# Filler products on TensorE in the routing chain and in the last down matrix of a two-layer decoder with experts

**Trace summary.** The page is one execution under the profiler, slowest core; times in us unless marked ns, Lnnn a source line. Parts: engine busy times, 40 slices in busy tenths (PEclk is TensorE's granted clock), DMA queues, the critical chain, the costliest instruction groups (busy, mean ns, idle before and its releaser), DMA issues.

```text
span 1241.3 us, 12058 instructions
## 1 busy us (share of the span) xinstructions
PE 900.9 (73%) x5118; PEld 424.9 (34%) x5118; DVE 272.8 (22%) x433; ACT 120.1 (10%) x299; POOL 21.1 (2%) x27
## 2 busy tenths in 40 slices
PE   7999999864656557474669999886666565747556
PEld 6866555321212122121114455532121212313112
DVE  4446633201101020202022241321020202020202
ACT  1000020100000000000002132010000000001000
POOL 1000010000000000000000100000000000000000
PEclk9999998887878777777879999898687887878787
DMA  9794245999999999999999525499999999999996
GB/s 343 197 345 173 77 195 189 399 421 427 429 429 425 429 429 428 428 426 428 420 410 411 228 111 203 184 405 430 428 427 429 428 426 430 430 427 426 429 418 274
DMA packets 50479, 446.62 MB, mean 360 GB/s; under 512 B 4608, under 2 KB 6952, under 8 KB 25856
## 3 DMA queue, kind: packets, MB, share of 16 engines
q1 hardware_dynamic: 49456, 443.31, 86.2%
q0 software_dynamic: 976, 2.63, 1.3%
HBM read 443.29 MB, written 2.62 MB: 359 GB/s over the span
## 4 chain that ended last, share of the span: by engine, by line
PE 46%; DMA 45%; SPq 4%; DVE 2%; issue 1%; ACT 1%; POOLq 0%; POOL 0%; DVEq 0%
PE ps L1073 45%; DMA ring<-in_moe_w_in 28%; DMA ring<-in_moe_w_out 17%; SPq L396 2%; SPq L311 2%; PE ps L1076 1%; DVE work L958 1%; DMA xs<-in_x 0%; DVE work L965 0%; DVE work L970 0%; DVE xs L697 0%; DVE work L960 0%; DVE xs L1011 0%; DVE work L704 0%; DVE work L691 0%
## 5 line engine op out<-in xcount | busy, mean ns | idle before, releaser
L1073 PE MATMUL ps<-ring,work 128*32 128x512 f32 (+1 forms) x3456 | 627.5, 704 | 263.6 <-DMA ring<-in_moe_w_in 178.9
L1073 PEld LDWEIGHTS ps<-ring,work 128*32 128x32 f32 (+1 forms) x3456 | 199.4, 137 | 643.5 <-issue 636.2
L1073 PE MATMUL ps<-work 128*128 128x128 f32 (+5 forms) x1090 | 195.0, 351 | 10.0 <-DVE work L944 4.4
L1073 PEld LDWEIGHTS ps<-work 128*128 128x128 f32 (+2 forms) x1090 | 140.2, 196 | 76.8 <-issue 60.8
L956 DVE TENSOR_SCALAR work<-work 128x512 f32<-128x512 f32 x16 | 6.8, 427 | 695.2 <-ACT work L591 695.2
L1076 PE MATMUL ps<-first,work 128*128 128x128 f32 x184 | 31.0, 323 | 57.8 <-DVE work L965 50.1
L539 ACT ACTIVATE work<-ps,first 128x128 f32<-128x128 f32 x120 | 34.3, 368 | 279.8 <-PE ps L1073 279.8
L1073 PE MATMUL ps<-work,ring 128*128 128x256 f32 x256 | 55.8, 380 | 1.3 <-issue 1.3
L958 DVE RECIPROCAL work<-work 128x512 f32<-128x512 f32 x16 | 53.6, 3353 | 0.6
L1073 PEld LDWEIGHTS ps<-work,ring 128*128 128x128 f32 x256 | 48.5, 190 | 8.8 <-issue 2.3
L596 ACT COPY work<-ps 128x512 f32<-128x512 f32 x32 | 18.8, 586 | 331.5 <-PE ps L1073 331.5
(11 more groups left out here) (114 smaller groups left out, 244.8 us busy)
## 6 DMA issues: line engine op xcount, KB each, us to landing
ring<-in_moe_w_in SPq DMA_DIRECT2D x116, 2048.0 KB, 19.8
ring<-in_moe_w_out SPq DMA_DIRECT2D x48, 2048.0 KB, 22.7
ring<-in_moe_w_out SPq DMA_DIRECT2D x36, 512.0 KB, 13.9
ring<-in_moe_w_in SPq DMA_DIRECT2D x16, 1024.0 KB, 20.2
ring<-in_hg_w_in SPq DMA_DIRECT2D x7, 2048.0 KB, 20.9
work<-in_moe_w_out SPq DMA_DIRECT2D x4, 2048.0 KB, 9.9
ring<-in_w_kv SPq DMA_DIRECT2D x4, 2048.0 KB, 22.7
ring<-in_moe_w_out SPq DMA_DIRECT2D x4, 1536.0 KB, 10.8
```

Source lines behind the costliest of these rows:

```text
L1073: return pe.matmul(o, l, r, start=start, stop=stop)
```

**Timings so far.**

| what | value |
|---|---|
| median of three runs | 1242.9 us |
| the profiled execution, its own time | 1243.24 us |
| its span in the trace | 1241.3 us |
| TensorE busy (matmul) | 900.9 us, 73% |
| chain that ended last: TensorE | 46% |
| chain that ended last: DMA | 45% |
| granted clock of TensorE, 204 to 206 and 206 to 210 us (routing, first layer) | 0.50 |
| the same, 790 to 793 us (routing, second layer) | 1.00 |
| the same, 796 to 800 us | 0.50 |
| the same, 809 to 820 us | 0.84 |
| the same, 1221 to 1227 us (last down matrix, second layer) | 0.50 |
| the same, 1227 to 1231 us | 0.98 |
| DMA share, 1227 to 1231 and 1231 to 1235 us | 0.37 and 0.02 |

**Reference program.**

```python
def hier_moe(h, w_group, b_group, w_expert, b_expert, w_in, w_out):
    ...
    g_logits = (ht @ w_group).astype(jnp.float32) + b_group.astype(jnp.float32)
    ...
    top_p, top_i = lax.top_k(jax.nn.softmax(e_logits, axis=-1), EXPERT_TOPK)
    ...
    def expert_block(args):
        xb, e = args
        hu = xb @ w_in[e]
        return (jax.nn.silu(hu[:, :EXPERT_FF]) * hu[:, EXPERT_FF:]) @ w_out[e]
    ...

for layer in range(DEPTH):
    x = x + mixer(rms_norm(x, mix_norm[layer]))
    x = x + hier_moe(rms_norm(x, ffn_norm[layer]), ...)
```

**Modification.** A function `keep_busy(n, bank)` multiplies a matrix of ones with the identity n times and writes the 128 x 128 result to the last quarter of a PSUM bank, where nothing reads it. No call of it waits for or signals a semaphore. It is called five times per layer: with 3, 1, 7 and 4 products in the routing chain, and with 12 products behind each of the row blocks k = 0, 1 and 2 of the last quad's down matrix.

```diff
+            def keep_busy(n, bank):
+
+                for i in range(n):
+                    mm(ps[:, bank, 384:512], ones[:], ident)
+
             def out_and_router(layer, n, c, lhs):
...
                 mm(ps[:, 6, 0:E], before, asg[:, 0, :]).then_inc(pos_done, 1)
+                keep_busy(3, 4)
                 pe.wait_ge(x_added, 4 * layer + 4)
                 transposes(n + 1, 1, 2, xs)
                 mm(ps[:, 7, 0:E], ones[:], asg[:, 0, :], True, False)
+                keep_busy(1, 4)
                 router(layer, 1)
...
                 first_half(0)
+                keep_busy(7, 6)
                 pe.wait_ge(asg_ready, 2 * layer + 2)
                 mm(ps[:, 7, 0:E], before, asg[:, 1, :], False, True).then_inc(pos_done, 1)
+                keep_busy(4, 6)
                 pe.wait_ge(xn_ready, (4, 6)[layer])
                 pe.wait_ge(pick_ready, P0 + 1)
                 first_half(1).then_inc(gat_done, 1)
...
                             for k in range(KF - 1):
                                 pe.wait_ge(down_part_in[k], 16 * GRP * (layer + 1))
                                 for half in range(2):
                                     down(group(r), half, [k])
+                                keep_busy(12, 5)
```

**Estimate beforehand.** TensorE and the waits around it were taken to set the end where the change acts. 10.5 us lost at the layer ends less 3 us gained in the routing made 7.5 us more: 1250.4 us, 8 times in 10 between 1246 and 1254.5.

**Effect.** The edit hardly moved the run time (+0.45%).

| | time before, median | time with the change, median | ratio and its 95% interval |
|---|---|---|---|
| first timing (5 and 5 runs) | 1241.47 us | 1247.22 us (1246.2 to 1248.85) | 1.0045 (1.0026 to 1.0064) |
| second timing (19 and 8 runs) | 1244.01 us | 1248.23 us (1247.22 to 1250.42) | 1.0041 (1.0024 to 1.0058) |

The kernel became slower, by 4 to 6 us by the medians and 5 to 5.6 us by the ratios. The profiled execution took 1246.58 us, its span 1244.6 us: 3.3 us more than the span before.

What follows compares the result with a forecast made beforehand.

Steps and rivals of the forecast that it cites:

- The cost at the ends: Last down matrix of each layer: thirty-six fillers delay the fourth block; 6.5 us lost in second layer, 4 to 5 in first.
- The price of one filler: Each filler product on TensorE: 3.84 / 16 = 0.24 us at the full clock.
- The gain in the routing: Gather and first up products: a held clock gives back 3.1 us, put at 2 us per layer, 3 us in sum.
- The discount for a clock that falls anyway: Routing: less than 2 us gained per layer if the clock falls despite the fillers.
- The discount for VectorE's copies: Routing: VectorE's copies may then end last, so 2 us per layer instead of 3.1 us.
- A second fall of the clock: The 0.84 stretch behind each routing: 1.8 us more gained, counted only if the clock is held everywhere.
- the strongest way to the other side: Clock held everywhere: 3.1 plus 1.8 us per routing, last blocks at full clock, about 1240.3 us; chance of faster 0.06.

**Why the prediction was right, and which term was off.**

The direction and the range were right: 1250.4 us was forecast, 1246 to 1254.5 as the range, and the two timings gave 1247.2 and 1248.2 us. That the time came so near is partly luck. The gain was forecast at a third of what it was, so the net loss was put at 7.5 us where 4 to 6 were timed, and the 3.3 us by which the two profiles differ, added to the 1242.9 us from which the forecast started, make 1246.2 us, the lower edge of the range.

**The main cause.** Twelve fillers behind each of three row blocks keep TensorE busy for 3 x 2.9 = 8.7 us at the end of each layer, where only 2.1 to 2.2 us were idle. Nothing hides the rest there, since the fourth block is the next in program order: it starts when the last filler is done and no longer when its weights land. With the change the two ends took 5.3 and 5.5 us more. With these fillers alone the kernel took 9.9 us more than before (1253.55 against 1243.68 us); with the routing fillers alone it took 8.8 us less (1234.92 us). The loss is larger than the gain, and that is the result.

**The cost at the ends: right.** The step was: thirty-six fillers less the idle time delay the fourth block, and in the first layer a raised clock gives some back. Forecast were 6.5 us in the second layer and 4 to 5 us in the first, 10.5 in sum; the traces show 5.5 and 5.3, 10.8 in sum, so the sum is nearer than its two terms, which missed in opposite directions. The price of one filler, 0.24 us, was right too: twelve took 2.94 us. The second layer came out below its 6.5 because more of it ran at the higher clock than before: the transposes took 0.98 us instead of 1.54, and the first three blocks moved the path on by 6.85 us (3.13 + 1.86 + 1.86) instead of 7.39. In the first layer the fourth block and the combine gave back 1.65 us (7.21 to 5.56), as forecast, but the transposes fell under the low clock and took 1.54 us instead of 0.88.

**The gain in the routing: right in its mechanism, a third of its size.** The step was that a held clock gives back 3.1 us per layer in the gather and the first up products, of which "I put 2 us per layer, and less if the clock falls anyway: in sum 3 us gained". (By its own rows the gather's share is 3.75 - 1.92 = 1.8 us and not 1.9, and the 3.1 are 3.0.) Measured were 4.6 and 4.3 us on TensorE, 8.9 in sum, of which 1.2 us did not come through the second layer's loads. The second layer's 4.3 us are 1.65 from the gather, 1.16 from the first up products and 1.63 from the gather of the next quad, less 0.11 by which the four fillers overran their wait, where 0.3 was forecast. Three things made the difference:

- The discount for a clock that falls anyway was not needed. The granted clock was 1.00 in both stretches that had 0.50 before, in both layers.
- The discount for VectorE's copies, which might then end last, was not needed. In the first layer the copy behind the gather ended at 206.30 us, and TensorE was busy with other gathers until the up products at 206.45 us. In the second layer the up products started within 0.1 us of the end of the gathers.
- A second fall of the clock, at the gather of the next quad, stayed out of the main sum: its 32 records took 5.46 us before and 3.84 after, 1.6 us per layer. The prediction had it as 1.8 us, but only in the case that it named as the strongest way to the other side.

That the clock carries this gain is shown by leaving out the seven fillers ahead of the second position product while the other eight of the routing stay (and none at the ends): the clock fell to 0.50 again, the gather took 3.62 us in place of 1.95, the routing took 39.0 and 39.3 us as before (39.4 and 39.3), and the one run took 1244.65 us, nothing less than before, where all fifteen alone gave 1234.92 us. The Trainium skill, "TensorE: Matmul & The Clock Gate", in its part on the clock gate, has it that "the default state is throttled, and activity releases the throttle"; the trace agrees, with 1.00 beside the fillers and 0.50 without the seven.

**The strongest way to the other side: half of it happened.** The rival forecast was about 1240.3 us, a gain. It wanted the clock held everywhere, at a gain of 4.9 us per routing, and the ends at the full clock throughout. The routing part came nearly whole (4.6 and 4.3 us). The ends did not: the first row block took 3.2 us where the others took 1.92, with a granted clock of 0.57 from 1219 to 1223 us, because its fillers stand behind it, and the clock fell after an idle 4.48 us ahead of the transposes. But even at the full clock 8.7 us of fillers would not have fitted 2.1 us.

**What to carry to other kernels.**

Filler products are worth their time where TensorE waits for another engine anyway, fewer of them than the wait is long, and ahead of work that the lower clock would double: fifteen small products in the routing gave 4.3 to 4.6 us per layer, and without the seven that stood in the longest wait they gave nothing. Whether those seven would have been enough was not tried. In program order a filler is not filler any more once the wait behind it has ended, so count them against the idle time that the trace shows at that place: 2.1 us were idle, 8.7 us were put in. And time two such edits apart: here one was worth 8.8 us and hidden by the other's 9.9.

**What the runs showed of the hardware.**

- The clock fell without a long idle wait. Before the change, in the second layer, it was 1.00 at 790 to 793 us, and fell to 0.50 around an idle 1.82 us and an idle 0.70 us, with products of 32 and 36 columns about them. Filling the 1.82 us with seven products or leaving them out decided the fall in both layers (1.00 or 0.50 behind it). The Trainium skill, "TensorE: Matmul & The Clock Gate", in the section "HAM oscillation — how this bites in real kernels", puts such a fall down to waits for a DMA between bursts of products; here the wait was for VectorE and shorter.
- The place of the fall is not the same each time. In the first layer of the profile before, the clock was 0.86 from 199 to 200 us and 0.50 from 200 to 201, when the only waits just ahead had been 0.64 and 0.20 us; with the fillers at the ends alone, where the routing is the same program, it was still 1.00 there and fell only in the wait of 1.82 us that follows.
- The first fall brought a second. With 0.50 at 796 to 800 us before the change, the clock was up again in the first up products, and fell once more at the next quad's gather some 10 us later. In the three profiles without the hold this gather took 5.3 to 5.5 us in both layers. In the five with all fifteen routing fillers it took 3.84 us, but for the second layer of the kernel with three fillers at the ends (5.46 us). So holding the first fall took away the second in nine layers of ten, though no filler stands near that gather.
- Of the 4.3 us that the second routing gained, 1.2 us went into the loads behind it (395.62 us before, 396.83 after; 397.31 with the routing fillers alone, 395.40 with them but for the seven, and 396.53 with the fillers at the ends alone, whose routing there was 1.25 us shorter than before by itself), while the first layer's loads took the same 400 us. Why the two layers differ was not tried.
- Some scatter lies ahead of all that was changed: the first position product started at 196.0 to 196.1 us in some profiles and at 198.1 to 198.6 us in others, and a row of 64 records at the start of the kernel took 14.05 us in the former and 15.83 to 16.23 us in the latter. The profile puts the granted clock at 1.00 there in either case, so the cause stays open. A difference of 2 us between two single profiles of this kernel can come from there. The single runs of the kernel before lay between 1237.8 and 1248.1 us, so a difference of a few us takes many runs to show.
